# Prompt experts of a decoder layer as dense products over the whole expert tables, in place of gathered rows

### Which function is being tuned?

```python
def _peer(x2d, w_q, sub_keys_1, sub_keys_2, u_tab, v_tab):
    ...
    def block(xb):
        q = jnp.dot(xb, w_q, preferred_element_type=jnp.float32)
        q = q.reshape(PEER_TOKEN_BLOCK, PEER_HEADS, 2, PEER_HALF_DIM)
        s1 = jnp.einsum('thd,kd->thk', q[:, :, 0], k1)
        s2 = jnp.einsum('thd,kd->thk', q[:, :, 1], k2)
        v1, i1 = lax.top_k(s1, PEER_TOPK)
        v2, i2 = lax.top_k(s2, PEER_TOPK)
        cand = (v1[..., :, None] + v2[..., None, :]).reshape(PEER_TOKEN_BLOCK, PEER_HEADS, -1)
        cidx = (i1[..., :, None] * PEER_N_KEYS + i2[..., None, :]).reshape(PEER_TOKEN_BLOCK, PEER_HEADS, -1)
        top, pos = lax.top_k(cand, PEER_TOPK)
        eidx = jnp.take_along_axis(cidx, pos, axis=-1)
        gate = jax.nn.softmax(top, axis=-1)
        ug = u_tab[eidx]
        act = jax.nn.gelu(jnp.einsum('td,thkd->thk', xb, ug, preferred_element_type=jnp.float32))
        vg = v_tab[eidx]
        out = jnp.einsum('thk,thkd->td', gate * act, vg.astype(jnp.float32))
        return out.astype(xb.dtype)
    ...

def _decoder_layer(...):
    ...
    h = _layer_norm(DEEPNORM_ALPHA * x + mix, ln1_g, ln1_b)
    f = _peer(h.reshape(-1, D_MODEL), peer_w_q, peer_sub_keys_1, peer_sub_keys_2,
              peer_u, peer_v).reshape(bsz, n_pos, D_MODEL)
    y = _layer_norm(DEEPNORM_ALPHA * h + f, ln2_g, ln2_b)
    return y, new_kv, ssm_state
```

### Which lines change?

For the prompt tokens no expert row is gathered any more. `peer_u`, laid out anew outside the timed kernel, streams in 128 slabs of 128 experts (1 MB each) through the weights' ring, and each slab is multiplied with all 256 tokens in 16 matmuls of 128x256 (2048 matmuls in all); ScalarE writes the gelu of all 16384 products of a token to `wt`. The picks of each token, as two key numbers and a gate, are turned by transposes; for each token VectorE makes two one-hot tiles (the second carries the gate), and one matmul of their product spreads the gates over the experts, first for slabs 0 to 79 and then for 80 to 127 (512 matmuls of 80 or 48 columns, in groups of four). VectorE multiplies these into `wt`. `peer_v` then streams in 128 loads of 1 MB, each with eight matmuls of 128x512 (1024 in all). The residual is added by transposing matmuls from the feature-major tokens, and the second norm is done for both token tiles at the end. The sample tokens' gathers stay. In the cut diff, lines without content are left out.

```diff
@@ -68,12 +68,17 @@
 HEADS = PT * PH
 PAIRED = PH // 2
 EA = PAIRED * PTOP
-LAG = 2
-AHEAD = 24
-ROWS = HEADS * PTOP
-DIAGS = 4
-URING, VRING = 4, 8
+URING = 4
 VA = 4
+SLABS = PK
+EARLY = 80
+GROUP = 4
+GROUPS = SEQ // GROUP
+GRING = 4
+SBANKS = 4
+VPAIRS = PK // 2
...
+        wt = at(lo_qkv, SLABS, SEQ)
...
+        picksT = r.take(3, SEQ)
+        hot1 = r.take(GRING, GROUP, EARLY)
+        hot2 = r.take(GRING, GROUP, PK)
...
+            stream(N_OUT + RING, N_U)
+            def slabs(lo, hi):
+                with sp.Fori(0, (hi - lo) // RING) as i:
+                    for k in range(RING):
+                        sp.wait_ge(used, i * RING + (N_U + lo - RING + k + 1))
+                        load(k, A["peer_ut"][i * RING + (lo + k)])
+            slabs(0, Y_SAMPLE)
             sp.wait_ge(ya_ready, 1)
             for c in range(2):
                 sp.dma_start(O["y"][SEQ:T, c * HALF:(c + 1) * HALF],
                              yt_a[c * SAMPLE:(c + 1) * SAMPLE, :]).then_inc(y_out, 16)
+            slabs(Y_SAMPLE, SLABS)
+            with sp.Fori(0, 2 * VPAIRS // RING) as i:
+                for k in range(RING):
+                    sp.wait_ge(used, i * RING + (N_V - RING + k + 1))
+                    load(k, A["peer_vt"][i * RING + k])
+            sp.wait_ge(residual_in, 2)
...
@@ -952,17 +983,7 @@
             ins.then_inc(var_done, 1)
-            for q in range(4):
-                pe.wait_ge(h_done, 4 * (q + 1))
-                for a in range(PT):
-                    n = PT * q + a
-                    if n >= 4:
-                        pe.wait_ge(ht_ready, n - 3)
-                    for t in range(4):
-                        ins = pe.transpose(ps[:, 4 + n % 4, t * P:(t + 1) * P],
-                                           xT[:, 4 * q + t, a * P:(a + 1) * P], ident)
-                    ins.then_inc(ht_done, 1)
+            pe.wait_ge(h_done, KT)
...
-            pe.wait_ge(ht_ready, 4 * PT)
-            pe.wait_ge(a_summed, 1)
-            halves(4, adiag[0:SAMPLE, 0:SAMPLE], htok_a[0:SAMPLE, :], True)
-            halves(4, pairs, acc_a, False).then_inc(a_f, 1)
-            for a in range(PT):
-                b0 = 4 * a
-                if a == 0:
+            def sample_summed():
+                pe.wait_ge(a_summed, 1)
+                halves(4, adiag[0:SAMPLE, 0:SAMPLE], htok_a[0:SAMPLE, :], True)
+                halves(4, pairs, acc_a, False).then_inc(a_f, 1)
+            def sample_joined():
+                pe.wait_ge(stat_in, 2)
+                pe.matmul(ps[:, 6, 0:2], joined, bnx, start=True, stop=True).then_inc(stat_done, 1)
+            def picks_turned(a):
+                pe.wait_ge(picked, a + 1)
+                for v in range(3):
+                    ins = pe.transpose(ps[:, 7, v * P:(v + 1) * P], picks[:, a, v, :], ident)
+                ins.then_inc(picks_done, 1)
+            def spread_gates(x):
+                n = EARLY if x < GROUPS else SLABS - EARLY
+                pe.wait_ge(hot_ready, x + 1)
+                if x >= SBANKS:
+                    pe.wait_ge(gated, x - SBANKS + 1)
+                for j in range(GROUP):
+                    ins = pe.matmul(ps[:, 4 + x % SBANKS, j * n:(j + 1) * n], hot2[:, x % GRING, j, :],
+                                    hot1[:, x % GRING, j, 0:n], start=(j == 0), stop=(j == GROUP - 1),
+                                    skip_group_check=True)
+                ins.then_inc(gate_done, 1)
+            for c in range(SLABS):
+                k = c % RING
+                pe.wait_ge(wsem[k], 16 * ((N_U + c) // RING + 1))
+                if c == 0:
+                    pe.wait_ge(qh_ready, KT + 2)
+                if c == 2:
                     pe.wait_ge(sx_ready, KT + 2)
-                else:
-                    pe.wait_ge(ya_ready, 1)
-                for q in range(4):
-                    pe.matmul(ps[:, b0 + q, :], adiag, htok[a][:, q * 512:(q + 1) * 512],
-                              start=True, stop=False, skip_group_check=True)
-                def head(h, first, blocks):
-                    for e in range(PTOP):
-                        n = first + e
-                        v = e % VRING
-                        pe.wait_ge(vsem[v], h * (16 * PTOP // VRING) + (16 * (n // VRING + 1) + (16 * EA // VA if v < VA else 0)))
-                        pe.wait_ge(dg_ready, h * PTOP + (n + 2))
-                        hold(pe)
-                        for q in range(blocks):
-                            ins = pe.matmul(ps[:, b0 + q, :], diag[:, e % DIAGS, :], vb[v][:, q * 512:(q + 1) * 512],
-                                            start=False, stop=True, skip_group_check=True)
-                        ins.then_inc(v_used2, 1)
-                if a == 0:
-                    with pe.Fori(0, PH - 1) as h:
-                        head(h, 0, 4)
-                    pe.wait_ge(stat_in, 2)
-                    pe.matmul(ps[:, 6, 0:2], joined, bnx, start=True, stop=True).then_inc(stat_done, 1)
-                    head(0, (PH - 1) * PTOP, 4)
-                else:
-                    with pe.Fori(0, PH - LAG) as h:
-                        head(h, EXPERTS, 4)
-                    with pe.Fori(0, LAG) as h:
-                        head(h, EXPERTS + (PH - LAG) * PTOP, 3)
-                    pe.wait_ge(quarter_used, VRING + LAG * PTOP)
-                    pe.matmul(ps[:, b0 + 3, :], ident, quarter, start=False, stop=True,
-                              skip_group_check=True).then_inc(quarter_done, 1)
+                if c >= SBANKS:
+                    pe.wait_ge(slab_done, c - SBANKS + 1)
+                matmuls(ps[:, c % SBANKS, 0:SEQ], lambda t: slot(k)[:, t, :], lambda t: xT[:, t, 0:SEQ],
+                        KT).then_inc(used, 1)
+                if c == S_FINAL:
+                    sample_summed()
+                if c == S_STAT:
+                    sample_joined()
+                if c in GATES_T:
+                    picks_turned(GATES_T.index(c))
+                if c >= EARLY:
+                    for x in range(2 * (c - EARLY), min(2 * (c - EARLY) + 2, GROUPS)):
+                        spread_gates(x)
+            for s in range(2):
+                for a in range(PT):
+                    for q in range(2):
+                        b = 4 * s + 2 * a + q
+                        if s == 0:
+                            pe.wait_ge(slab_done, SLABS - SBANKS + b + 1)
+                        for t in range(4):
+                            kt = 8 * s + 4 * q + t
+                            ins = pe.matmul(ps[:, b, t * P:(t + 1) * P], xT[:, kt, a * P:(a + 1) * P], adiag,
+                                            start=(t == 0), stop=False, skip_group_check=True)
+                ins.then_inc(residual_in, 1)
+                for m in range(VPAIRS):
+                    n = N_V + s * VPAIRS + m
+                    k = n % RING
+                    pe.wait_ge(wsem[k], 16 * (n // RING + 1))
+                    if s == 0:
+                        pe.wait_ge(gated, GROUPS if 2 * m < EARLY else 2 * GROUPS)
+                    for cc in range(2):
+                        for a in range(PT):
+                            for q in range(2):
+                                ins = pe.matmul(ps[:, 4 * s + 2 * a + q, :], wt[:, 2 * m + cc, a * P:(a + 1) * P],
+                                                ring[:, k, cc * HALF + q * 512:cc * HALF + (q + 1) * 512],
+                                                start=False, stop=True, skip_group_check=True)
+                    ins.then_inc(used, 1)
+                    if s == 0:
+                        for x in range(GROUPS + 2 * m, min(GROUPS + 2 * m + 2, 2 * GROUPS)):
+                            spread_gates(x)
...
-            for q in range(4):
-                for a in range(PT):
-                    n = PT * q + a
-                    act.wait_ge(ht_done, n + 1)
-                    act.activation(htok[a][:, q * 512:(q + 1) * 512], ps[:, 4 + n % 4, :], ACT.Copy).then_inc(ht_ready, 1)
...
+            def picks_exp(a):
+                act.wait_ge(idx_ready, PH * (a + 1))
+                act.activation(picks[:, a, 2, :], picks[:, a, 2, :], ACT.Exp).then_inc(ge_ready, 1)
+            def stage_picks(a):
+                act.wait_ge(picks_done, a + 1)
+                act.activation(picksT[:, :, a * P:(a + 1) * P], ps[:, 7, 0:3 * P].rearrange("p (v t) -> p v t", v=3),
+                               ACT.Copy).then_inc(picks_ready, 1)
+            for c in range(SLABS):
+                act.wait_ge(used, N_U + c + 1)
+                if c == Y_SAMPLE:
+                    act.wait_ge(y_out, 2 * 16)
+                act.activation(wt[:, c, :], ps[:, c % SBANKS, 0:SEQ], ACT.Gelu_apprx_tanh).then_inc(slab_done, 1)
+                if c == S_STAT:
                     sample_root(2)
-                if h == PH:
-                    norm_sqrt(0)
-            norm_sqrt(1)
+                for a in range(PT):
+                    if c == GATES_T[a] - 6:
```

(221 more changed lines are left out.)

65 lines of the change are left out of this document (11 added, 54 removed).

### What did one profiled run look like?

How to read it: one execution, slowest core, us unless ns; L and a number is a source line. 1 busy time by engine, 2 the same in 40 slices (tenths; PEclk the granted TensorE clock), 3 DMA queues, 4 the chain that set the end, 5 groups by cost and what they waited for, 6 DMA issues and landing times.

```text
span 2675.1 us, 24049 instructions
## 1 busy us (share of the span) xinstructions
PE 2223.6 (83%) x9018; PEld 1304.8 (49%) x9018; DVE 1522.6 (57%) x2405; ACT 199.0 (7%) x376; POOL 883.0 (33%) x828
## 2 busy tenths in 40 slices
PE   8999999987779999798996778777767777677778
PEld 6666667642228888687882223233223332233223
DVE  7799830100027666766677665566665766655654
ACT  0111120210000100001111000000000000000000
POOL 0111111110001443431536445454434454445441
PEclk9999999999889999899998999999999999999999
DMA  5233377889998999997899999999999999999997
GB/s 209 97 123 119 112 271 271 314 319 419 376 369 356 405 422 422 421 421 328 329 368 401 422 422 421 422 414 421 415 422 413 414 418 418 419 422 415 415 421 298
DMA packets 138516, 955.27 MB, mean 357 GB/s; under 512 B 16448, under 2 KB 19264, under 8 KB 29888
## 3 DMA queue, kind: packets, MB, share of 16 engines
q0 software_dynamic: 101376, 725.66, 65.9%
q1 hardware_dynamic: 37056, 228.53, 21.7%
HBM read 946.23 MB, written 6.85 MB: 356 GB/s over the span
## 4 chain that ended last, share of the span: by engine, by line
DMA 41%; PE 27%; DVE 17%; POOL 7%; issue 7%; ACT 1%; SPq 0%; DVEq 0%; POOLq 0%; ACTq 0%
DMA arena<-in_peer_u,arena 30%; PE ps L573 7%; PE ps L550 6%; POOL arena L1402 6%; DVE arena L1812 5%; DMA arena<-in_peer_v,arena 5%; DMA arena<-in_w 5%; PE ps L635 4%; PE ps L1010 3%; PE ps L784 2%; PE ps L717 1%; DVE arena L1741 1%; POOL arena L1375 1%; DVE arena L1683 1%; DMA arena<-in_cache 1%
## 5 line engine op out<-in xcount | busy, mean ns | idle before, releaser
L1010 PE MATMUL ps<-arena 128*128 128x512 f32 x1984 | 929.2, 620 | 318.3 <-DVE arena L1826 308.8
L1812 DVE CUSTOM_DVE_ANT_0 arena<-arena 128x2048 f32<-128x2048 f32 x256 | 586.4, 2291 | 455.6 <-DMA arena<-in_peer_u,arena 455.4
L1010 PEld LDWEIGHTS ps<-arena 128*128 128x128 f32 x1984 | 379.2, 198 | 867.4 <-issue 867.1
L550 PE MATMUL ps<-arena 128*128 128x256 f32 (+1 forms) x2560 | 572.9, 385 | 21.4 <-DVE arena L1782 19.3
L550 PEld LDWEIGHTS ps<-arena 128*128 128x128 f32 x2560 | 487.9, 192 | 98.7 <-DVE arena L1782 21.3
L1402 POOL DMA_INDIRECT arena<-in_peer_u,arena x256 | 324.5, 1268 | 608.2 <-DVE arena L1812 561.6
L1402 POOL DMA_INDIRECT arena<-in_peer_v,arena x256 | 296.3, 1158 | 107.4 <-issue 71.6
L573 PE MATMUL ps<-arena 128*128 128x320 f32 x768 | 216.3, 437 | 0.0
L1375 POOL DMA_INDIRECT arena<-in_peer_u,arena x64 | 88.1, 1377 | 359.8 <-DVE arena L1710 193.9
L1755 DVE SCALAR_TENSOR_TENSOR arena<-arena 128x2048 f32<-128x2048 f32 x63 | 148.3, 2354 | 79.6 <-DMA arena<-in_peer_v,arena 75.3
L1741 DVE CUSTOM_DVE_ANT_0 arena<-arena 128x2048 f32<-128x2048 f32 x64 | 146.2, 2294 | 64.6 <-DMA arena<-in_peer_u,arena 64.2
(11 more groups left out here) (256 smaller groups left out, 1392.3 us busy)
## 6 DMA issues: line engine op xcount, KB each, us to landing
arena<-in_w SPq DMA_DIRECT2D x188, 1024.0 KB, 8.1
arena<-in_cache POOLq DMA_DIRECT2D x48, 768.0 KB, 8.2
arena<-in_cache POOLq DMA_DIRECT2D x16, 1024.0 KB, 7.8
arena<-in_w SPq DMA_DIRECT2D x16, 768.0 KB, 8.5
arena<-in_peer_u,arena POOLq DMA_INDIRECT x320, 17.3
arena<-in_peer_v,arena POOLq DMA_INDIRECT x320, 18.5
out_kv<-arena SPq DMA_DIRECT2D x4, 960.0 KB, 11.5
arena<-in_xT SPq DMA_DIRECT2D x4, 640.0 KB, 7.8
```

The source lines that it names most:

```text
L550: ins = pe.matmul(out, lhs(k), rhs(k), start=(k == 0), stop=(k == n - 1))
L1010: ins = pe.matmul(ps[:, b0 + q, :], diag[:, e % DIAGS, :], vb[v][:, q * 512:(q + 1) * 512], start=False, stop=True, skip_group_check=True)
L1812: dve.tensor_tensor_reduce(ub[k], ub[k], htok[n // EXPERTS], 1.0, 0.0, ALU.mult, ALU.add, act_[:, place:place + 1]).then_inc(u_used, 1)
```

### What were the times without the change?

| | before |
|---|---|
| time, median of 3 runs | 2672.17 us (2668.02 to 2676.98) |
| span of the profiled execution | 2675.1 us |
| TensorE matmul busy | 2223.6 us (83%) |
| VectorE busy | 1522.6 us (57%) |
| GpSimd busy | 883.0 us (33%) |
| ScalarE busy | 199.0 us (7%) |
| moved by DMA | 955.27 MB, 357 GB/s on average |
| of it by GpSimd's queue | 725.66 MB, 65.9% of 16 DMA engines' span |

### What happened to the run time?

Change in run time: +23.6%.

The changed kernel takes 3305.61 us (median of 4 runs, 3304.11 to 3307.99), against 2673.4 us before (also the median of 4): 1.236 times as long, 95% interval 1.235 to 1.238. The profiled execution has a span of 3302.3 us, 627 us more than before.

A forecast was written before the change was run, and what follows sets the result against it. The prediction took TensorE alone to set the end: 1392 us start + 890 slabs + 882 `peer_v` + 120 gates + 30 tail = 3314 us, plus perhaps 10 of stalls; forecast 3325 us, between 3250 and 3410.

The forecast's parts named there:

- the gathered stage was bound by its DMA: Prompt's expert stage, 1270 us in the kernel before: DMA engines full at 417 to 420 GB/s, TensorE busy three quarters.
- the change moves the bound to TensorE: Changed expert stage: 256 MB stream in place of 512 MB of gathered rows, and TensorE alone sets the end.
- The slabs were priced as the query projection's tiles: `peer_u` products: 128 slabs, each shaped like a query tile, take 870 to 905 us; the sum used 890.
- Its lower bound: Low end of the slab price: 16 query tiles in 109 us, 6.8 us each, giving 870 us.
- The 1024 `peer_v` matmuls: Products of 512 columns at the end: 0.86 us each, 882 us in all.
- The 512 gate matmuls: Spreading of gates, 80 or 48 columns each: 0.13 to 0.31 us for one, 120 us taken for all.
- the lower bound: Low end of the price of one gate matmul of 80 or 48 columns: 0.13 us.
- The upper bound: High end of one gate matmul's price: 0.31 us, where two of 128 columns took 0.61 us.
- The start of the slabs: End of the stage before: about 1402 us, some 10 us less without transposes to token-major, so 1392 us.
- residual, sums, tail and stalls: Residual transposes, the sample's sums, last norm and store: some 30 us; stalls at the gates: perhaps 10 us.
- top-k, gelus, one-hots and gating hide behind the slabs: VectorE's top-k, one-hots and gating, and the gelus, should hide behind the slabs and add no time.
- The way to the other side that was named: Overlapping record pairs halve a long stream's price: slabs and rows 885 us, end near 2430 us; faster given 2%.

### Why was the prediction right?

The main cause of the outcome is that the change trades 512 MB of DMA, which filled a stage of 1270 us, for float32 matmuls over all 16384 experts, which keep TensorE busy for about 1890 us (1395 to 3285 us) at a granted clock of 1.00; 256 MB of loads are left and hide behind them. The forecast was 3325 us, the time 3305.61 us. The steps, in their order:

- That the gathered stage was bound by its DMA was right. With half rows gathered, and TensorE's and VectorE's work and the number of gathers kept, the kernel before took 2299.3 us in place of 2669.9 us, and TensorE went from 73% to 99% busy between 1500 and 2000 us.
- That the change moves the bound to TensorE was right. Halving every load of the changed kernel moved it from 3305.6 to 3304.6 us; leaving out half of the slab matmuls moved it to 2865.7 us.
- The slabs were priced as the query projection's tiles, 870 to 905 us. They took 6.95 us each, 890 us for 128. The estimate was good because the same shape, back to back at the same granted clock of 1.00, stood in the trace before. Its lower bound was a misreading: it put 16 query tiles in the 109 us from 1296 to 1405 us, because 512 records stand there. By line, only 442 of them are of the tiles, which makes 13.8 tiles:

```profile
L550 PE MATMUL ps<-arena 128*128 128x256 f32 x442 | 97.5, 380 | 0.0
```

  The sum used 890 us, which does not rest on that bound.
- The 1024 `peer_v` matmuls were priced at 882 us, from the last 75 matmuls of the kernel before. They took 0.858 us each in the unbroken chain, 879 us.
- The 512 gate matmuls were put at 120 us, bounded by 0.13 and 0.31 us for one. Without them the kernel took 3192.8 us, so they cost 113 us, 0.220 us each. A price that falls with the columns, as the lower bound has it, is not what was paid: 80 columns cost 0.218 us and 48 columns 0.215 us. The two weight loads, which are the same for both, fit this; no run took them away, so this cause is not shown. The upper bound halves the 0.61 us that the timeline shows for two matmuls, and that includes the end of the last one. The distance to the next tile, in the same trace of the kernel before, is 0.44 us, 0.22 us for one, and 512 times that is 113 us:

```profile
1301.44 0.61 PE L972 MATMUL ps<-arena 128*128 128x128 f32 x4
1301.88 7.07 PE L550 MATMUL ps<-arena 128*128 128x256 f32 x32
```

  That 120 us came so close owed something to luck: it was picked from a range of 67 to 159 us.
- The start of the slabs, forecast for 1392 us, was 1395 us. For residual, sums, tail and stalls 40 us were allowed. From the last matmul to the end it is 18 us; with the terms above (1395 + 890 + 879 + 111 + 18 = 3293 us, gates by the timeline) some 9 us are left of the 3302 us span for the rest. Most of the 23 us by which the forecast lay above the span is here and in the gates.
- That top-k, gelus, one-hots and gating hide behind the slabs was right: VectorE waited 619 us for TensorE in front of the gating, and with gates, one-hots and gating left out the kernel won only the gate matmuls' own time.
- The way to the other side that was named, records that overlap so that a stream goes at half the price, did not occur. What would in fact have turned the sign was the data type: with both products in float16, and the tables cast by the DMA, the same plan took 2143.4 us, and with the one-hots in float16 too 2114.1 us, 0.79 of the kernel before. Those two compute the layer at lower precision, so they are no answer to the same task where float32 products are wanted.

### What carries over to other kernels?

Before gathers are replaced by a dense pass, write down the price per MB of table on both sides: here 1 MB was 2.5 us of DMA and 6.95 us of float32 matmuls, so that halving the bytes had to lose: 512 MB gathered are about 1280 us, 256 MB multiplied about 1770 us. The same MB costs 1.75 us of TensorE in float16 and 2.46 us to load, and then the dense plan is the faster one and the load is the larger limit. Read the price of a short instruction from the distance between starts, not from its duration: 0.22 us in place of 0.31 us here. When a stage is full on one engine, look how far below the next one lies: the gathers had been hiding 858 us of matmuls in 1270 us.

### What did the runs show of the hardware?

- A float32 matmul is two records in the profile and takes four times the float16 time: 0.434 against 0.109 us for 128x128 by 256 columns, 0.858 against 0.215 us by 512 columns, all at a granted clock of 1.00.
- Small float32 matmuls had a floor: 0.215 us each with 48 columns, 0.218 us with 80 and 0.223 us with 128, though the profile shows 192 ns for each of their two weight loads. In float16 the same gate matmuls of 80 columns passed at four in 0.15 us.
- A casting DMA from GpSimd's queue, float32 in memory to float16 in SBUF, took in 1 MB every 2.46 us, 426 GB/s on the float32 side, where the plain gathers had 417 to 420 GB/s; it cost GpSimd 0.53 us to start.
- VectorE's comparison with two per-partition scalars on a 128x128 tile did not get much faster with float16 in and out: 322 ns against 372 ns where both ran beside the gated slabs.
